# Dealing out the modulation steps, the kernels' transfers and the gelus of a state-space layer anew

**Trace summary.** How to read it: one execution, slowest core, us unless ns; L and a number is a source line. 1 busy time by engine, 2 the same in 40 slices (tenths; PEclk the granted TensorE clock), 3 DMA queues, 4 the chain that set the end, 5 groups by cost and what they waited for, 6 DMA issues and landing times.

```text
span 3578.5 us, 41262 instructions
## 1 busy us (share of the span) xinstructions
PE 3144.9 (88%) x17590; PEld 2570.4 (72%) x17590; DVE 1692.4 (47%) x2667; ACT 990.0 (28%) x1496; POOL 66.9 (2%) x99
## 2 busy tenths in 40 slices
PE   7987687899977969999987889999899989876899
PEld 7974385777777948887724568888788868773798
DVE  5684153167755643334245443332433243675554
ACT  3311131122233432223213332222322223222443
POOL 0010100000000000000000000000000000000000
PEclk9997798989998989999969999999999999987999
DMA  5548642324333412223200012223222233000253
GB/s 202 184 154 278 208 156 79 129 98 142 139 109 124 157 65 96 91 83 120 77 24 1 1 48 94 94 85 104 82 96 81 96 110 121 33 27 0 83 174 133
DMA packets 70169, 373.56 MB, mean 104 GB/s; under 512 B 18505, under 2 KB 19817, under 8 KB 35105
## 3 DMA queue, kind: packets, MB, share of 16 engines
q1 hardware_dynamic: 53744, 350.77, 28.5%
q0 software_dynamic: 6160, 17.26, 1.6%
q10 hardware_dynamic: 10080, 2.89, 0.5%
HBM read 365.16 MB, written 3.29 MB: 103 GB/s over the span
## 4 chain that ended last, share of the span: by engine, by line
PE 81%; DVE 11%; ACT 3%; issue 2%; DMA 2%; ACTq 1%; POOL 0%; DVEq 0%; POOLq 0%
PE bank L274 17%; PE bank L276 17%; PE bank L275 17%; PE bank L1183 3%; PE bank L773 2%; PE bank L2028 2%; PE bank L2520 1%; PE bank L2513 1%; ACTq L838 1%; PE bank L1968 1%; PE bank L581 1%; PE bank L2044 1%; DVE w_lo L261 1%; PE bank L1271 1%; PE bank L1771 1%
## 5 line engine op out<-in xcount | busy, mean ns | idle before, releaser
L261 DVE TENSOR_TENSOR w_lo<-ring,w_hi 128x1024 fp32r<-128x1024 f32 (+3 forms) x527 | 572.0, 1093 | 710.4 <-ACT w_hi L253 709.1
L274 PE MATMUL bank<-x_hi,w_hi 128*128 128x256 f32 (+1 forms) x2480 | 842.2, 340 | 58.5 <-DVE x_lo L340 36.6
L275 PE MATMUL bank<-x_lo,w_hi 128*128 128x256 f32 (+1 forms) x2480 | 835.9, 337 | 0.0
L276 PE MATMUL bank<-x_hi,w_lo 128*128 128x256 f32 (+1 forms) x2480 | 835.7, 337 | 0.0
L253 ACT CAST w_hi<-ring 128x1024 fp32r<-128x1024 f32 (+3 forms) x527 | 491.6, 944 | 908.0 <-PE bank L276 809.6
L274 PEld LDWEIGHTS bank<-x_hi,w_hi 128*128 128x128 f32 x2480 | 472.6, 191 | 114.0 <-issue 24.2
L275 PEld LDWEIGHTS bank<-x_lo,w_hi 128*128 128x128 f32 x2480 | 472.7, 191 | 50.7 <-issue 1.2
L276 PEld LDWEIGHTS bank<-x_hi,w_lo 128*128 128x128 f32 x2480 | 472.7, 191 | 49.7
L274 PE MATMUL bank<-u_hi,w_hi 128*128 128x512 f32 (+1 forms) x704 | 264.0, 375 | 3.1 <-DVE w_lo L261 3.0
L276 PE MATMUL bank<-u_hi,w_lo 128*128 128x512 f32 (+1 forms) x704 | 255.4, 363 | 0.0
L275 PE MATMUL bank<-u_lo,w_hi 128*128 128x512 f32 (+1 forms) x704 | 255.3, 363 | 0.0
(11 more groups left out here) (526 smaller groups left out, 4168.4 us busy)
## 6 DMA issues: line engine op xcount, KB each, us to landing
ring<-in_ada_s SPq DMA_DIRECT2D x40, 1024.0 KB, 9.5
ring<-in_conv_in SPq DMA_DIRECT2D x32, 1024.0 KB, 4.9
ring<-in_ada_r SPq DMA_DIRECT2D x32, 1024.0 KB, 5.0
ring<-in_f00a SPq DMA_DIRECT2D x22, 1024.0 KB, 4.9
ring<-in_f01a SPq DMA_DIRECT2D x22, 1024.0 KB, 4.9
ring<-in_f10a SPq DMA_DIRECT2D x22, 1024.0 KB, 4.9
ring<-in_f11a SPq DMA_DIRECT2D x22, 1024.0 KB, 4.8
ring<-in_ple SPq DMA_DIRECT2D x32, 640.0 KB, 3.9
```

The lines of the kernel that those rows point to most:

```text
L261: dve.tensor_tensor(fr(lo[:, 0:w]), self.ring[:, c % NS, at:at + w], hi[:, 0:w], SUB).then_inc(*self.lo_done.up())
L274: pe.matmul(out, wh, xh, start=start and k == 0, stop=False)
L275: pe.matmul(out, wh, xl, start=False, stop=False)
L276: mm = pe.matmul(out, wl, xh, start=False, stop=stop and end)
```

**Old kernel.**

| what | us |
|---|---|
| median of 3 runs | 3587.57 (3584.52 to 3589.97) |
| the profiled execution's own time | 3579.83 |
| its span in the profile | 3578.5 |
| TensorE busy | 3144.9 (88%) |
| VectorE busy | 1692.4 (47%) |
| ScalarE busy | 990.0 (28%) |
| GpSimd busy | 66.9 (2%) |

**Task.**

```python
u, z = jnp.split(x @ w_in, 2, axis=-1)
lam = lax.complex(lam_re, lam_im); dt = jnp.exp(log_dt)[:, None]
a_bar = jnp.exp(lam * dt)
b_bar = ((a_bar - 1.0) / lam)[..., None] * b_mat
bu = jnp.einsum("blgh,gph->blgp", ug, b_bar)
states = lax.associative_scan(_ssm_combine, (a_seq, bu), axis=1)[1]
y = jnp.einsum("blgp,ghp->blgh", states, c_mat).real + d_skip * ug
y = jax.nn.gelu(y.reshape(bsz, seqlen, D_INNER))
y = y * jax.nn.sigmoid(y @ w_glu + b_glu)
return (y * jax.nn.silu(z)) @ w_out
```

**Patch.** Three things change, and no arithmetic. The 40 chunks are no longer consumed in lots of 4, 6 and 5 but in ones and twos between the steps; the row copies on ScalarE and the row stores on GpSimd move to match. The eight transfers of a block's kernels are begun by GpSimd (`toeplitz`) in place of ScalarE, on semaphores of GpSimd's kind. The first three blocks' gelus stand ahead of ScalarE's wait for the last stores and its last loads.

```diff
--- before.py
+++ after.py
@@ -637,7 +637,7 @@
     s = m.signals(pe="u_in_mm glu turned v_done k_done w_done z_done y_done y_turned",
                   act="u_out z_silu cond dt er_exp trig rot_bank zc yc yp gelu gate",
                   dve="dt_th trig_in ab ca rot back y_sum",
-                  pool="zeroed tt0", pdma="par", dma="u_wrote_a u_wrote_b u_in_a u_in_b y_wrote y_in", adma="toe_a toe_b yl_wrote yl_in")
+                  pool="zeroed tt0", pdma="par", dma="toe_a toe_b u_wrote_a u_wrote_b u_in_a u_in_b y_wrote y_in", adma="yl_wrote yl_in")
     u_wrote, u_in, toe = (s.u_wrote_a, s.u_wrote_b), (s.u_in_a, s.u_in_b), (s.toe_a, s.toe_b)
     ada = m.ada
     c0, cg = m.first_chunk["ssm_in"], m.first_chunk["glu"]
@@ -645,6 +645,7 @@
     tile_bank = lambda i: bank[3 + i % 4][:, 0:T]
     tile_done = lambda i: m.given[c0 + i // 2] if i % 2 else s.u_in_mm.at(i // 2 + 1)
     block = lambda i: slice(BG * i, BG * i + BG)
+    kernels = lambda i: flat(ABs[i % 2]).rearrange("p (g n) -> p g n", g=BG)
 
     fill = lambda i, b, local: 8 * i + 4 * local + b
 
@@ -672,6 +673,17 @@
     def y_read(eng, i, read):
         for k in range(BM * i, BM * i + BM):
             eng.dma_start(YF[:, k, :, :], by_head(sc2, k)).then_inc(*read.up())
+
+
+    def toeplitz(i):
+        pool.wait_ge(*s.rot_bank.at(8 * i + 8))
+        if i >= 2:
+            pool.wait_ge(*s.y_done.at(i - 1))
+        else:
+            pool.wait_ge(*s.tt0.at(i + 1))
+        for k in range(SL):
+            pool.dma_start(TTs[i % 2][k * GH:(k + 1) * GH, :, k * GH:P],
+                           kernels(i)[0:GH, :, 0:(SL - k) * GH]).then_inc(*toe[i % 2].up())
 
     def pooled():
         for dst, name in ((lre, "s_lre"), (lim, "s_lim"), (ldt, "s_ldt"), (b1f, "s_b1"), (b2f, "s_b2"),
@@ -686,15 +698,19 @@
             u_write(k)
             u_read(k - 1)
         u_read(KT - 1)
+        toeplitz(0)
+        ada_pool(m, ada, 1)
+        toeplitz(1)
         ada_pool(m, ada, 1)
         for i in range(3):
-            ada_pool(m, ada, 1)
             if i:
                 pool.wait_ge(*s.y_in.at(BM * i))
             y_write(pool, i, s.y_wrote)
             pool.wait_ge(*s.y_wrote.at(BM * i + BM))
             y_read(pool, i, s.y_in)
-        ada_pool(m, ada, 1)
+            ada_pool(m, ada, 1)
+            if i < 2:
+                toeplitz(i + 2)
 
     def tensor():
         def ring_bank(n):
@@ -775,24 +791,31 @@
         turn_b(0)
         pe.wait_ge(*s.cond.at(1))
         pe.wait_ge(*s.z_silu.at(KT))
-        ada_tensor(m, ada, 4)
+        ada_tensor(m, ada, 1)
         inputs(0)
+        ada_tensor(m, ada, 2)
         local(0)
-        ada_tensor(m, ada, 6)
-        for i in range(4):
-            if i < 3:
-                turn_b(i + 1)
+        ada_tensor(m, ada, 2)
+        for i in range(3):
+            turn_b(i + 1)
+            ada_tensor(m, ada, 2)
             if i:
                 outputs_turned(i - 1)
             turned_in(i)
-            if i < 3:
-                ada_tensor(m, ada, 5)
-                inputs(i + 1)
+            ada_tensor(m, ada, 2)
+            inputs(i + 1)
+            ada_tensor(m, ada, 2)
             turned_back(i)
-            if i < 3:
-                local(i + 1)
-                ada_tensor(m, ada, 5)
+            ada_tensor(m, ada, 2)
+            local(i + 1)
+            ada_tensor(m, ada, 2)
             outputs(i)
+            ada_tensor(m, ada, 1)
+        outputs_turned(2)
+        turned_in(3)
+        ada_tensor(m, ada, 2)
+        turned_back(3)
+        outputs(3)
         outputs_turned(3)
 
         def glu(i, ks):
@@ -824,19 +847,11 @@
                 act.copy(flat(ABT[:, 4 * b:4 * b + 4, :]), bank[n % 3][:, :]).then_inc(*s.rot_bank.up())
 
         def leave_local(i):
-            KS = flat(ABs[i % 2]).rearrange("p (g n) -> p g n", g=BG)
+            KS = kernels(i)
             for b in range(4):
                 n = fill(i, b, 1)
                 act.wait_ge(*s.k_done.at(4 * i + b + 1))
                 act.copy(flat(KS[0:GH, 4 * b:4 * b + 4, :]), bank[n % 3][0:GH, :]).then_inc(*s.rot_bank.up())
-            act.wait_ge(*s.rot_bank.at(8 * i + 8))
-            if i >= 2:
-                act.wait_ge(*s.y_done.at(i - 1))
-            else:
-                act.wait_ge(*s.tt0.at(i + 1))
-            for k in range(SL):
-                act.dma_start(TTs[i % 2][k * GH:(k + 1) * GH, :, k * GH:P],
-                              KS[0:GH, :, 0:(SL - k) * GH]).then_inc(*toe[i % 2].up())
 
         act.wait_ge(*s.par.at(7))
         act.activation(w1, ldt, ACT.Exp).then_inc(*s.dt.up())
@@ -856,38 +871,42 @@
             act.wait_ge(*tile_done(KT + i))
             act.activation(Zs[:, i, :].rearrange("p (s c) -> p s c", s=SL),
                            tile_bank(KT + i).rearrange("p (c s) -> p s c", s=SL), ACT.Silu).then_inc(*s.z_silu.up())
-        leave_turned(0)
-        leave_local(0)
-        ada_scalar(m, ada, 1)
         def leave_outputs(i):
             act.wait_ge(*s.y_turned.at(i + 1))
             if i:
                 act.wait_ge(*s.y_wrote.at(BM * i))
             act.copy(flat(YP), bank[5][:, :]).then_inc(*s.yp.up())
 
+        def gelu(i):
+            two = slice(BM * i, BM * i + BM)
+            act.wait_ge(*s.y_sum.at(i + 1))
+            act.activation(yf[:, two, :], yf[:, two, :], ACT.Gelu_apprx_tanh).then_inc(*s.gelu.up())
+
+        leave_turned(0)
+        leave_local(0)
         for i in range(4):
             if i < 3:
                 leave_turned(i + 1)
+            if i == 1:
+                ada_scalar(m, ada, 1)
             if i:
                 leave_outputs(i - 1)
             act.wait_ge(*s.z_done.at(i + 1))
             if i:
                 act.wait_ge(*s.y_done.at(i))
             act.copy(flat(ZB), bank[4][:, :]).then_inc(*s.zc.up())
+            ada_scalar(m, ada, 1)
             if i < 3:
                 leave_local(i + 1)
-                ada_scalar(m, ada, 1)
             act.wait_ge(*s.y_done.at(i + 1))
             act.copy(YC, bank[5][:, :]).then_inc(*s.yc.up())
         leave_outputs(3)
         y_write(act, 3, s.yl_wrote)
+        for i in range(3):
+            gelu(i)
         act.wait_ge(*s.yl_wrote.at(BM))
         y_read(act, 3, s.yl_in)
-        ada_scalar(m, ada, 1)
-        for i in range(4):
-            two = slice(BM * i, BM * i + BM)
-            act.wait_ge(*s.y_sum.at(i + 1))
-            act.activation(yf[:, two, :], yf[:, two, :], ACT.Gelu_apprx_tanh).then_inc(*s.gelu.up())
+        gelu(3)
         for i in range(KT):
             act.wait_ge(*(m.given[cg + i // 2] if i % 2 else s.glu.at(i // 2 + 1)))
             act.activation(uf[:, i, :], bank[i][:, 0:T], ACT.Sigmoid,
```

**Forecast.** The prediction took ScalarE's issue and the gaps it leaves in the modulation loads as the bound, with TensorE next. About 16 us there plus about 4 us at the end make 20 us: 3567 us, between 3556 and 3582.

**Effect.** Change in run time: -0.94%.

| | median us | runs | ratio to before, 95% interval |
|---|---|---|---|
| before | 3586.05 | 3583.63 to 3589.97 (4) | |
| changed | 3553.28 | 3548.36 to 3556.01 (4) | 0.9906 (0.9889 to 0.9923) |

The change makes the kernel 32.8 us faster; 20 were forecast, and the time lies just under the range. The profiled executions differ by less, 3578.5 against 3553.4 us of span. In these two traces the gated product begins 32.4 us sooner (442.40 against 409.99), and from there to the end the same work takes 3136.1 and 3143.4 us. These 7.3 us lie in later stages, whose code did not change.

The account below looks back on a forecast made before the run.

Parts of the forecast that it names:

- The limit: State-space layer, 300 to 425 us: the same bytes at the earlier transfer rate would take 96 us, so at most 29 us won.
- the discount: Same stretch: about 16 us expected in place of 29, as TensorE's work and the transfers' waits meet in small pieces.
- The cause: State-space layer: ScalarE's issue of each block's eight kernel transfers, 22.0% of the chain, about 44 us, keeps TensorE waiting.
- The gelus: Layer's end: the gated product's early part no longer waits for the last loads' issue, about 4 of 17.5 us.
- GpSimd's price: GpSimd in each block: eight issues cost some 10 us; three blocks have over 30 us of slack, the last some 18.
- The way to a slower kernel: GpSimd's queue drains late, each block's outputs wait some 8 us longer: about 3603 us; chance of slower 0.08.

**Why the prediction put the gain too low.**

**The limit was found rightly.** The prediction held that in this layer the modulation loads could be packed denser and that at most 29 us were to be won up to the last turning back. It came 28.1 us sooner (at 397 in place of 425 us), and the transfers' share from 300 us up to it rose from 0.79 to 1.01. That this lies so near the 29 us is in part chance, for up to 300 us the share fell, from 0.96 to 0.84.

**The step that failed** is the discount: of the 29 us only 16 were expected, because TensorE, busy 93 of 125 us, was held to be the next limit, and its work and the waits for loads to meet in small pieces. TensorE was not the next limit: with each modulation chunk loaded by half the changed kernel took 28.6 us less still. Nor were its 93 us fixed. They had been read at a granted clock of 0.74 (a share of 2.4 GHz); after the change it was 0.88, and about as many matmuls (645 in place of 652) took 75.6 us. Steps of one or two chunks keep some of the ring's four slots loading behind every other step, so the loads hardly pause. The mis-sized term measured 28 in place of 16 us.

**The cause was named wrongly, too.** The prediction led with ScalarE, held 15 us a block by its own eight issues, 22.0% of the chain of waits. The main cause of the gain is the dealing out of the chunks in ones and twos: alone, with ScalarE still held, it made the kernel 20.9 us faster (3566.15 us, ratio 0.9945, 0.9930 to 0.9959). The issue moved to GpSimd alone brought 4.9 us (0.9987, 0.9978 to 0.9997): the chain then ran through the load of the fifth chunk of each lot of five, which could only begin when the lot's first chunk had been used, and took 5.5 to 8.0 us. Two waits lay side by side, and the chain showed the longer one: with the issue moved, TensorE's waits for ScalarE fell from 13.8 to 0.7 us, and its waits for loads grew from 28.1 to 35.3 us. Behind the deal and the early gelus the move brought about 6 us more (3559.50 to 3553.28 us); the runs of these two kernels overlap (3554.1 to 3562.9, 3548.4 to 3556.0), so the size is uncertain. Nor need it be ScalarE's freedom alone: issued by GpSimd, the same bytes made fewer packets, and the packets of ScalarE's and GpSimd's queues took 18 in place of 24 us of the 16 transfer engines' time. No run tells the two apart.

**The gelus** were sized rightly: about 4 us were forecast. In the changed kernel 13.2 in place of 17.5 us lie between the last turning back and the gated product, and set early alone they made the kernel 5.1 us faster. The three parts alone, 20.9, 4.9 and 5.1 us, add up to 30.9 of the measured 32.8 us.

**GpSimd's price** was put at 10 us a block, and was 4.4 to 4.6 us for eight issues. The way to a slower kernel that the prediction named, outputs that wait because GpSimd's queue drains late, did not come about: the kernel transfers landed in 6.3 to 13.2 us. A store behind them waited 10.5 us, off the chain.

**What stays open:** how the deal's gain splits between the loads that no longer pause and TensorE's clock. With the chunks dealt out alone, the stretch from the first chunk to the last turning back became 20.9 us shorter. In it TensorE's busy time for the same matmuls fell from 122.1 to 106.3 us, its idle time only from 44.6 to 39.5 us. So 15.8 us of the gain show as faster work. Whether the loads would have let the kernel end as soon at the old clock, or the clock rose only because the chunks came evenly, no run shows, for none held the clock fixed. From 300 us on, the granted clock was 0.74 to 0.77 with lots of five or of four and one, and the inputs of the third and fourth block took 6.2 to 7.0 us each. With the chunks dealt out alone it was 0.84, and they took 4.2 and 3.8 us; the first block's, at a granted clock of 1.00 (the upper level, 2.4 GHz), took 3.8 us before the change. In the 20 us ahead of the steps at 7.0 us TensorE had idled two to five times, 0.7 to 5.3 us at a time. Dealt out, it idled once a block for up to 8.8 us, for ScalarE, but worked without a pause from there to its inputs. Even the changed kernel has one inputs step of 7.0 us, the second block's, right behind a wait of 3.8 us for a chunk. Cutting the lots of five in four and one won only a part (3569.26 us with the issue on GpSimd).

**What to carry to other kernels.**

Where one engine draws background loads from a ring, deal the draws out in portions smaller than the ring, one behind each other step: a lot of one more than the ring's slots runs into a whole load, and between lots the full ring loads nothing. A large entry in the chain of waits tells what ended last, not what its removal brings; look at which wait runs beside it (here the loads' own share of 0.79), for that is what the time falls back to. And busy time that was read at a low granted clock is no floor: here the 93 us became 76.

**What the runs showed of the hardware.**

For these small transfers (16 rows, in pieces of 64 to 448 bytes but for the first of each eight) ScalarE's queue was the slower issuer. In the kernel before, in the three blocks whose issues lie on the chain of waits, its issues took 0.6 to 0.8 us until the seventh or eighth of a block, which held it up to 10.1 us; in the changed kernel GpSimd took 0.5 to 0.6 us for each of 32. Issue to landing was 16.2 us in the median (up to 30.6) from ScalarE and 10.6 us (up to 13.2) from GpSimd. The queue totals of the two traces differ by 7744 packets less on ScalarE's queue and 1216 more on GpSimd's for the same 32 transfers (2.4 MB). With the chunks dealt out and the gelus early, all packets of these two queues in the layer, 4.6 MB either way, took about 24 us of the 16 transfer engines' time (14.1% of 168 us) with the issue on ScalarE and 18 us (11.6% of 158 us) with it on GpSimd.

The Trainium skill, "DMA: Bandwidth & Descriptors", section "Issuing engine by pattern", says: "HWDGE (sync/scalar) is generally faster; SWDGE (gpsimd) is generally more flexible." For this pattern, beside dense loads, the two traces show the opposite, 7.4 to 15.4 us on ScalarE against 4.4 to 4.6 us on GpSimd for eight issues, and the measurement decides.
